# A two-block decoder in float32: order of sums, weights' splits and turns around seven norms, and a position bias laid out by query

### Which function is being tuned?

```python
def rms_norm(x, g):
    xf = x.astype(jnp.float32)
    y = xf * lax.rsqrt(jnp.mean(xf * xf, axis=-1, keepdims=True) + NORM_EPS)
    return (y * g.astype(jnp.float32)).astype(x.dtype)
def sq_relu_mlp(h, w_up, w_down):
    u = jnp.einsum('btd,df->btf', h, w_up)
    return jnp.einsum('btf,fd->btd', jnp.square(jax.nn.relu(u)), w_down)
# first block
for layer in range(DEPTH):
    u = rms_norm(h, mix_norm_g[layer])
    h = h + (even_mixer if layer % 2 == 0 else diff_mixer)(u, ...)
    h = h + sq_relu_mlp(rms_norm(h, mlp_norm_g[layer]), mlp_w_up[layer], mlp_w_down[layer])
return rms_norm(h, final_norm_g)
# second block, neighbourhood attention
bias = rpb.astype(jnp.float32)[:, dr[:, None, :, None] + NA_WIN_H - 1,
                               dc[None, :, None, :] + NA_WIN_W - 1]
s_win = jnp.where(in_win[:, None, :], s_win + bias[None], -1e30)
```

### What was edited?

Five things are changed, all in the order of instructions but the last.

- n0: the first quarter of the weight's split stands ahead of the first `uTh` and `uTl`, behind no longer.
- n1, n3, n5: TensorE turns the late tiles inside the second feature block of phase 0 (at k = 4 and 6), not between the phases. DVE adds h of tile 3 between the first and the last four `uTl`, and makes both late means before it scales a tile.
- n2, n4, final: the small means of two tiles follow one another (`means`), then the two scalings. Sums come ahead of weight splits, and in n4 ahead of the products with the gain, which now are written by `dve_product_gain` and come later; ACT squares them in `gain_squares`. The split of the second next piece stands behind all squares on ACT, and behind the gain products on DVE.
- nq (n4): TensorE turns the late tiles inside feature block 3 of phase 0.
- bias: `pool_pad` moves on POOL from behind n4 to between n1 and n2, and there gathers all 64 slices from the padded table into a second table in memory, laid out by head and query. `pool_bias` then fetches a head's tile with one DMA.

The diff, cut to its core:

```diff
@@ act_norm and dve_norm of n0 @@
+            split_part("act", TAKES[0], 0, 4)
             for k in range(KT):
-                if k % 2:
+                if k % 2 and k > 1:
                     split_part("act", TAKES[0], k // 2, 4)
...
@@ dve_add_norm: n1, n3, n5 @@
-            if norm in NORMS:
-                dve_parts(dve, norm, 0)
...
+            dve_parts(dve, norm, 0, range(4))
+            add(1, 3)
+            dve_parts(dve, norm, 0, range(4, KT))
             mean(2)
-            if norm not in SOON:
-                add(1, 3)
+            mean(3)
             scaled(2)
-            mean(3)
             scaled(3)
             split("dve", tag + (1, 1), 2)
...
@@ pe_first @@
             for ph in range(2):
-                if ph:
-                    pe_turned(pe, norm, 2)
-                    pe_turned(pe, norm, 3)
                 for f in range(2):
                     for k in range(KT):
+                        if not ph and f and k in (4, 6):
+                            pe_turned(pe, norm, k // 2)
...
@@ @@
+        def dve_product_gain(dve, tag, m, t):
+
+            i, c = {3: (t, 1), 4: (t, 0), 5: (2 + t, 1), 6: (2 + t, 0)}[m]
+            s = slice(c * 512, (c + 1) * 512)
+            if m == 4 and t == 0:
+                dve.wait_ge(*gain_in.at("fg"))
+            dve.wait_ge(*v_add.at(((tag, "down", 3), c, i)))
+            dve.tensor_tensor(xn[i][:, s], h[:, i, s], fgain[:, s], ALU.mult).then_inc(
+                *v_add.next(((tag, "down", 3), c, i, "gain")))
...
@@ act_mlp: n2, n4, final @@
             split("act", down + (6,))
             squares(1, 2)
+            squares(1, 3)
             if norm in NORMS:
                 act_parts(act, norm, 0)
-            squares(1, 3)
+            gain_squares(1, 2)
+            gain_squares(1, 3)
+            squares(0, 2)
+            gain_squares(0, 2)
+            squares(0, 3)
+            gain_squares(0, 3)
             split("act", down + (6,), 2)
-            squares(0, 2)
-            squares(0, 3)
...
@@ dve_mlp: n2, n4, final @@
+            def means(i, j):
+                mean(i)
+                mean(j)
...
+                    second_mean(i)
+                    second_mean(j)
...
             add(3, 4, 0)
+            gained(4, 0)
+            gained(3, 0, 1)
             add(3, 4, 1)
-            mean(0)
+            gained(4, 1)
+            means(0, 1)
             scaled(0)
-            mean(1)
             scaled(1)
             add(3, 5, 0)
+            add(3, 5, 1)
             split("dve", down + (6,))
-            add(3, 5, 1)
             if norm in NORMS:
                 dve_parts(dve, norm, 0)
+            gained(5, 0, 1)
             add(3, 6, 0)
             if norm in SOON:
+                gained(6, 0)
                 add(3, 6, 1)
+                gained(6, 1)
                 split("dve", down + (6,), 2)
-            mean(2)
...
+                means(2, 3)
+                scaled(2)
+                scaled(3)
+                dve_parts(dve, norm, 1)
...
@@ pe_nq @@
+                        if not ph and f == 3 and k in (2, 5):
+                            pe_turned(pe, "n4", 2 if k == 2 else 3)
...
@@ pool_pad @@
+            for hh in range(8):
+                for e in range(8):
+                    src = bass.AP(pad.tensor, hh * 15 * 128 + e * 128 + 32, [[1, 16], [128, 8], [1, 48]])
+                    pool.dma_start(by_query[hh, e * 16:(e + 1) * 16], src).then_inc(*query_in.next("by query"))
...
@@ pool_bias @@
-            for e in range(8):
-                src = bass.AP(pad.tensor, hh * 15 * 128 + e * 128 + 32, [[1, 16], [128, 8], [1, 48]])
-                pool.dma_start(bias48[e * 16:(e + 1) * 16], src).then_inc(*bias_in[hh % 2].next(*([("bias", hh)] if e == 7 else [])))
...
+            pool.dma_start(bias48, by_query[hh]).then_inc(*bias_in[hh % 2].next(("bias", hh)))
...
@@ pool_program @@
-            run(pool_norm(pool, "n1"), pool_norm(pool, "n2"), pool_lambda(pool))
+            run(pool_norm(pool, "n1"), pool_pad(pool), pool_norm(pool, "n2"), pool_lambda(pool))
...
-            run(pool_norm(pool, "n4", True), pool_pad(pool))
+            run(pool_norm(pool, "n4", True))
```

More of the change, by code:

```diff
@@ L678, in pe_turned, with act_parts @@
                     t.then_inc(*p_turn.next((norm, ph, k)))
-        def act_parts(act, norm, ph):
+        def act_parts(act, norm, ph, ks=range(KT)):
             _, gname, g0 = NORMS[norm]
             s = slice(ph * 256, ph * 256 + 256)
-            for k in range(KT):
+            for k in ks:
                 if k < 4:
@@ L689, in act_parts, with dve_parts @@
                     *a_part.next((norm, ph, k)))
-        def dve_parts(dve, norm, ph):
+        def dve_parts(dve, norm, ph, ks=range(KT)):
             _, gname, g0 = NORMS[norm]
             s = slice(ph * 256, ph * 256 + 256)
-            for k in range(KT):
+            for k in ks:
                 dve.wait_ge(*a_part.at((norm, ph, k)))
@@ L705, in squares @@
                 act.wait_ge(*a_sq.now(0 if scratch else 1))
-                act.activation(scratch or Q[0 if gain else i % 2][:, 0:512], h[:, i, c * 512:(c + 1) * 512], ACT.Square,
+                act.activation(scratch or Q[i % 2][:, 0:512], h[:, i, c * 512:(c + 1) * 512], ACT.Square,
                                accum_out=nrm[:, i, c:c + 1]).then_inc(*a_sq.next((tag, c, i)))
[L708 to L712, removed]
             for g in range(2):
@@ L753, in mean @@
                     *v_norm.next((norm, "ms", i)))
[L754 to L763, removed]
-            def scaled(i):
[L766 to L774, removed]
+            def scaled(i):
+                dve.wait_ge(*g_pow.at((norm, i)))
+                dve.tensor_scalar(xn[i], h[:, i, :], nrm[:, i, 5:6], None, ALU.mult).then_inc(*v_norm.next((norm, "x", i)))
             for g in range(2):
@@ L989, in dve_product @@
                 *v_add.next((tag, q, m, t), *([((tag, "down", 3), c, i)] if final else [])))
-            if final and gain:
-                dve.wait_ge(*v_add.now())
-                if m == 3 and t == 0:
-                    dve.wait_ge(*gain_in.at("fg"))
-                dve.tensor_tensor(xn[i][:, c * 512:(c + 1) * 512], hc, fgain[:, c * 512:(c + 1) * 512], ALU.mult).then_inc(
-                    *v_add.next(((tag, "down", 3), c, i, "gain")))
+        def dve_product_gain(dve, tag, m, t):
[6 more added lines that the diff above has]
+                *v_add.next(((tag, "down", 3), c, i, "gain")))
         def pe_mlp(pe, tag, src, norm):
@@ L1060, in add, with gained @@
                 for t in ts or (0, 1):
-                    dve_product(dve, tag, q, m, t, gain)
+                    dve_product(dve, tag, q, m, t)
+            def gained(m, *ts):
+                for t in ts if gain else ():
+                    dve_product_gain(dve, tag, m, t)
             def mean(i):
```

86 lines of the change are left out of this document (36 added, 50 removed).

### What does the profiler show before the change?

How to read it: one execution, slowest core, us unless ns; L and a number is a source line. 1 busy time by engine, 2 the same in 40 slices (tenths; PEclk the granted TensorE clock), 3 DMA queues, 4 the chain that set the end, 5 groups by cost and what they waited for, 6 DMA issues and landing times.

```text
span 2085.5 us, 26974 instructions
## 1 busy us (share of the span) xinstructions
PE 2037.8 (98%) x10541; PEld 1639.4 (79%) x10545; DVE 1400.5 (67%) x2057; ACT 920.6 (44%) x1498; POOL 298.5 (14%) x396
## 2 busy tenths in 40 slices
PE   8999999999999999999999999999999999999997
PEld 7766578888888877688888879767877888888886
DVE  5889755866867378757668595365655455866767
ACT  4246555454454255444535452244333334453453
POOL 4420100000000122100000003270544230000000
PEclk9999999999999999999999999999999999999999
DMA  8520113233233432133332323531220333233331
GB/s 216 146 77 26 31 41 112 73 116 124 82 102 105 109 94 71 55 101 108 101 101 101 121 79 94 125 80 41 61 81 21 101 101 112 81 102 102 121 101 61
DMA packets 170600, 191.78 MB, mean 92 GB/s; under 512 B 24165, under 2 KB 128922, under 8 KB 170474
## 3 DMA queue, kind: packets, MB, share of 16 engines
q1 hardware_dynamic: 160592, 173.93, 26.7%
q0 software_dynamic: 9552, 16.01, 3.3%
q10 hardware_dynamic: 330, 0.12, 0.0%
HBM read 177.70 MB, written 3.22 MB: 87 GB/s over the span
## 4 chain that ended last, share of the span: by engine, by line
PE 82%; DVE 10%; ACT 3%; issue 3%; DMA 1%; POOL 0%; ACTq 0%; POOLq 0%; DVEq 0%
PE banks L500 71%; DVE wl L421 2%; PE banks L3018 1%; PE banks L3137 1%; PE banks L1695 1%; ACT wh L417 1%; PE banks L1731 1%; DVE big L1684 1%; DMA big<-even_cmp_w 1%; PE banks L1617 1%; DVE sm L1643 1%; PE banks L1480 1%; DVE sm L2169 1%; ACT big L2182 1%; DVE uTl L696 1%
## 5 line engine op out<-in xcount | busy, mean ns | idle before, releaser
L500 PE MATMUL banks<-uTh,wh 128*128 128x512 f32 (+1 forms) x1424 | 549.7, 386 | 5.9 <-DVE uTl L696 1.7
L500 PE MATMUL banks<-uTh,wl 128*128 128x512 f32 (+1 forms) x1424 | 538.8, 378 | 0.0
L500 PE MATMUL banks<-uTl,wh 128*128 128x512 f32 (+1 forms) x1424 | 538.3, 378 | 0.0
L500 PE MATMUL banks<-wh,hTr 128*128 128x512 f32 x1264 | 399.7, 391 | 1.0 <-DVE wl L421 0.7
L421 DVE TENSOR_TENSOR wl<-stg,wh 128x2048 fp32r<-128x2048 f32 x129 | 303.1, 2350 | 136.8 <-ACT wh L417 136.3
L417 ACT ACTIVATE wh<-stg 128x2048 fp32r<-128x2048 f32 x141 | 268.3, 1903 | 254.6 <-PE banks L500 238.7
L500 PEld LDWEIGHTS banks<-uTh,wh 128*128 128x128 f32 x1424 | 268.7, 189 | 56.3 <-issue 3.3
L500 PEld LDWEIGHTS banks<-uTh,wl 128*128 128x128 f32 x1424 | 268.3, 188 | 50.8
L500 PEld LDWEIGHTS banks<-uTl,wh 128*128 128x128 f32 x1424 | 269.0, 189 | 47.3 <-issue 0.5
L500 PEld LDWEIGHTS banks<-wh,hTr 128*128 128x128 f32 x1264 | 237.8, 188 | 51.2 <-DVE wl L421 1.1
L500 PE MATMUL banks<-wl,hTr 128*128 128x512 f32 x728 | 270.6, 390 | 0.0
(11 more groups left out here) (386 smaller groups left out, 2907.9 us busy)
## 6 DMA issues: line engine op xcount, KB each, us to landing
stg<-mlp_w_up SPq DMA_DIRECT2D x32, 1024.0 KB, 5.3
stg<-mlp_w_down SPq DMA_DIRECT2D x24, 1024.0 KB, 5.5
stg<-w_in SPq DMA_DIRECT2D x20, 1024.0 KB, 5.2
stg<-w_up SPq DMA_DIRECT2D x16, 1024.0 KB, 5.3
stg<-w_down SPq DMA_DIRECT2D x12, 1024.0 KB, 5.6
big<-mlp_w_down SPq DMA_DIRECT2D x8, 1024.0 KB, 7.9
stg<-odd_w_in SPq DMA_DIRECT2D x16, 512.0 KB, 5.0
t<-p POOLq DMA_DIRECT2D x124, 64.0 KB, 2.0
```

The source lines that it names most:

```text
L500: t = pe.matmul(outp, x, y, start=(start and k == 0 and m == 0), stop=(stop and k == n - 1 and m == 2), skip_group_check=onto)
```

### How long did it take before?

| | us |
|---|---|
| median of 3 runs | 2087.7 (2087.07 to 2092.11) |
| the profiled execution | 2087.37 |
| its span, first to last instruction | 2085.5 |
| TensorE busy in it | 2037.8 |
| DVE, ACT, POOL busy | 1400.5, 920.6, 298.5 |

### What was predicted before the run?

TensorE, busy for 98% of the span, was taken as the bound, so only its waits counted. Terms +0.2 - 1.6 + 0.7 + 2.4 - 0.6 + 0 = +1.1 us, with both clock falls +4.5: 2091.9 us, range 2084.2 to 2094.2.

### What happened to the run time?

About level: a run takes 0.28% more time than it did.

| | before | after |
|---|---|---|
| median of six runs each | 2087.67 us (2087.07 to 2092.11) | 2096.23 us (2094.49 to 2097.34) |
| ratio, with its 95% interval | 1 | 1.0028 (1.0016 to 1.0040) |
| profiled execution: time, span | 2087.4, 2085.5 | 2095.58, 2093.8 |
| its mean granted clock | 0.995 | 0.992 |

A forecast was written before the change was run, and what follows sets the result against it.

The forecast's parts named there:

- one stop of 3.1 us in front of tile 0's turns: n4, first half: waits for a weight and two turns become one TensorE stop of 3.1 us.
- one of 3.4 that `wl` ends: n4, second half: TensorE stops 3.4 us in nq for the late split of ("nq", 1).
- 0.7 in n2: n2: new TensorE wait of 0.7 us (0.4 to 1.0) for the next weight's second piece, split later.
- n1, n3, n5: These norms: TensorE's wait for uTl shrinks, a gain of 0.53 us each, 1.6 us in all.
- n4's schedule: n4 without the clock: phase 1 of nq begins at 1267.3 against 1264.9, +2.4 us.
- Final: Final norm: paired means hide a POOL wait and the "issue" wait goes; gain 0.6 us, at least 0.4.
- Bias: Gathers on POOL between n1 and n2: nobody else waits for them; price 0, -0.5 to +1 us.
- the clock: Behind each of n4's two new stops: a fall to half clock, 1.7 us each, bounds 0 and 1.9.
- (a): Schedule as forecast, but the clock holds at one or both n4 stops: +1.1 to +2.8, 2088.5 to 2090.2 us; chance 0.27.
- (b): The late piece isn't late: n2's and n4's new stops vanish, only POOL's order costs; -3.0, 2084.4 us; chance 0.13.
- (c): Every reachable wait goes and no new one comes: -7.3, 2080.1 us; chance 0.07.
- (d): Gathers into memory hold up mlp0's loads, past 18.8 us for the one issued at 338.88: 2102 or 2107 us; chance 0.06.

The follow-up runs named there:

- e5: Changed kernel with the split of the second next weight piece at n2 and n4 put back to its early place on ACT and DVE; ratio 0.9996.
- e8: Kernel before with only ACT's split of the second next piece at n2 and n4 moved behind the last squares; ratio 1.0016.
- e6: Changed kernel with POOL taking both first powers of a tile pair ahead of both second ones at n4; its only profiled execution took 2093.0 us.
- e2: Changed kernel with n0's part undone; ratio 1.0011.
- e9: The changed kernel run once more, the very same program; ratio 1.0025.
- f2: Changed kernel with the bias part undone; ratio 1.0022.
- e3: Kernel before with the bias part alone; ratio 0.9998.
- my own version: Against before: n1, n3, n5, final, nq's turns as changed; n2, n4 with sums, then split, then gain products, POOL's powers paired; 0.9965, again 0.9968.

### Why was the prediction right or wrong?

**Right: what is late.** Slower by the late split of ("nq", 1) behind all squares, one stop of 3.1 us in front of tile 0's turns (3.17 listed, 3.33 with the 0.16 of the reckoning), one of 3.4 that `wl` ends (3.60), 0.7 in n2 (0.69): all stand in the rows, and e5 and e8 show the cause of the stop in n2 and of the second one in n4, by taking it out and by putting it in alone. For the first stop e6 shows POOL's order as 0.95 of it.

**Sizes.** n0 0.3 for 0.2. n1, n3, n5 -0.45 for -0.53: I had the wait for POOL vanish whole, and 0.41 of it stays. n4's schedule +2.6 for +2.4, of which 0.16 is the bias part's: nq starts 0.30 earlier, not 0.44, and its stop is 3.65, not 3.4, since the squares come at 0.82, not 0.74. The change did more there than move them: each now waits for the one directly before it (`a_sq.now(0)`), where it had waited for the one before the last (`a_sq.now(1)`), and came at 0.61. The last power took 1.05, not 0.55, but that costs nothing by the rows: behind the scaling that waits for it DVE stands idle for TensorE all the same.

```profile
1246.95 0.69 DVE L943 TENSOR_TENSOR h<-h,banks 128x512 f32<-128x512 f32 x1 [0.72 <-PE banks L501]
```

Final -0.4 for -0.6. Bias 0 for 0 but for the 0.16. Together +1.9 by these steps (0.3 - 1.35 + 0.7 + 2.6 - 0.4), +1.1 predicted.

**The step that failed is the clock.** The prediction charged 1.7 us for each n4 stop, because both were longer than any that had passed without a fall. Shown in its place: the first never had one. It stands in five traces (after, e2, e5, e9, f2) at a clock of 1.00, while the shorter one of e6, 2.22 us, had one. The second stop, at 3.6, stands in five (after, e2, e6, e9, f2) and has its fall in all, at 1.5 us. A third fall, behind the 1.59 us stop for `big`, which has the same length in before and after, comes in those same five and in e3, and in none of the other eight traces; it costs 1.6. So two falls were charged and two came, 3.1 us for 3.4, but one of them at a place that I did not look at: that the clock's sum came out is luck. The length of the stop is thus no sufficient measure. The rule as the prediction took it from the Trainium skill (TensorE: Matmul & The Clock Gate, Part 1), that an idle array falls to half clock, agrees with the second stop and not with the first. Why the fall at 1376 comes stays open: in five of its six traces n4 has a fall 119 us ahead of it, in e3 n4 has none, and it was not tried alone.

**The range.** The steps sum to +1.9 and 3.1, which is +5.0, and the difference of the means is +5.2. By the ratio the time lies inside the range; the median of the six runs lies above it because I set the sum against one profiled execution and gave no width to the stretches that come and go. They differ from run to run of one program: 2.5 against -1.9 between 100 and 215 us. The small sample of before happened to be on its low side.

**The rivals.** (a) is half the truth: the clock held at one of the two stops, but the fall at 1376 made up for it, so (a)'s time of at most 2090.2 did not come. (b) is refuted by the rows at 671.58 and 1262.59, (c) by the same. (d) would have needed a load of 18.8 us; beside the gathers the one issued first there took 5.4, and the longest, for `big`, 8.9; before, the same two took 5.3 and 7.8. There the rule on transfers under 512 bytes, which the prediction took from the Trainium skill (DMA: Bandwidth & Descriptors, Specifications), has the direction at most: a gather took 2.6 us, where one into SBUF took 2.2 before, and TensorE waited for no load there.

### What carries over to other kernels?

When sums and small means are pulled ahead on one engine, look at what large piece now stands behind them on that engine and the next, and who needs it: here TensorE stood 3.6 us for a weight split that had stood early enough before. Where a tile needs two answers from another engine, pairing the means of two tiles calls for the same order there: in n4 that alone took 0.95 us off the first stop. Reordering can also tighten a wait, as it did for the squares. Compare two kernels by the steps between the same instructions in their traces, since stretches at half clock come and go with the run and hide what a change of some microseconds did; one trace does not tell how often they come, and the mean granted clock of many runs does.

### What did the runs show of the hardware?

- A longer stop of TensorE does not always cost the clock more than a shorter one. With 0.16 us added to the listed length: the stop of 3.3 us in n4 left the clock at 1.00 in all five of its traces and the one of 3.75 halved it in all five; one of 2.4 (e6) halved it and one of 2.8 (e8) did not, each in its one trace; the one for `big`, 1.75 in all fourteen traces, halved it in six. A fall costs 1.5 to 1.6 us in n4 and at 1376, and 2.9 at 103 us.
- POOL's power of 128x1 takes 0.55 us, but 1.05 in the row at 1243.74, where DVE's scaling runs until 1244.38. In my own version the same instruction takes 0.93 beside a product that DVE runs from 1235.43 to 1236.11, and 0.55 with DVE idle beside it. Beside a DVE sum that reads PSUM (`banks`) it was not longer: the last two rows, from the kernel before, show 0.55.

```profile
1235.43 0.68 DVE L952 TENSOR_TENSOR p<-h,big 128x512 f32<-128x512 f32 x1
1235.59 0.93 POOL L608 TENSOR_TENSOR nrm<-nrm,half 128x1 f32<-128x1 f32 x1 [0.24 <-DVE nrm L1054]
1238.01 0.55 POOL L608 TENSOR_TENSOR nrm<-nrm,half 128x1 f32<-128x1 f32 x1 [1.49 <-DVE nrm L1054]
...
333.28 0.68 DVE L740 TENSOR_TENSOR h<-h,banks 128x512 f32<-128x512 f32 x1
333.44 0.55 POOL L603 TENSOR_TENSOR nrm<-nrm,half 128x1 f32<-128x1 f32 x1 [12.30 <-DVE nrm L752]
```

  The powers of 1.05 and 0.93 end 0.41 us after DVE does. The Trainium skill (SBUF — State Buffer, "SBUF: two separate sides") says that DVE and GpSimd share one pair of ports, which certain operations of DVE hold for a whole instruction while the other engine is blocked; these rows agree with it.
- Squares that each wait for the one before, with the read of their sum, follow one another at 0.82 us, where the square alone takes 0.63. Where they wait for the one before the last, as in the kernel before, they follow at 0.61:

```profile
1254.28 0.62 ACT L1013 ACTIVATE q<-t 128x512 f32<-128x512 f32 x1
...
1254.89 0.62 ACT L1008 ACTIVATE q<-h 128x512 f32<-128x512 f32 x1
```
